# Modulation weights contracted by TensorE on column strips in four pieces, with the loads and the work of the beginning in a new order

**Profile.** The page is one execution under the profiler, slowest core; times in us unless marked ns, Lnnn a source line. Parts: engine busy times, 40 slices in busy tenths (PEclk is TensorE's granted clock), DMA queues, the critical chain, the costliest instruction groups (busy, mean ns, idle before and its releaser), DMA issues. The chain is left out here.

```text
span 876.5 us, 13099 instructions
## 1 busy us (share of the span) xinstructions
PE 837.7 (96%) x4781; PEld 661.6 (75%) x4781; DVE 609.5 (70%) x712; ACT 471.5 (54%) x861; POOL 476.7 (54%) x363
## 2 busy tenths in 40 slices
PE   2799899999999999999999999999999999999997
PEld 2578687777877777876777777778788888887885
DVE  3888863798694897776887857996401265697775
ACT  7677333876345776436855437754454641333452
POOL 6053665455564545563454654666778712236884
PEclk9999999999999999999999999999999999999999
DMA  9912011102110120120121013151211561202222
GB/s 322 353 39 61 1 49 49 49 1 73 49 49 25 49 70 4 49 73 17 32 73 34 17 49 121 51 166 49 73 48 54 208 207 48 85 25 97 97 96 96
DMA packets 75586, 68.11 MB, mean 78 GB/s; under 512 B 3652, under 2 KB 65156, under 8 KB 75524
## 3 DMA queue, kind: packets, MB, share of 16 engines
q1 hardware_dynamic: 75408, 67.25, 23.9%
q10 hardware_dynamic: 116, 0.03, 0.0%
HBM read 58.88 MB, written 8.39 MB: 77 GB/s over the span
## 5 line engine op out<-in xcount | busy, mean ns | idle before, releaser
L647 POOL TENSOR_TENSOR w_lo<-w_raw,w_hi 128x512 fp32r<-128x512 f32 x140 | 189.8, 1357 | 250.1 <-ACT w_hi L1225 249.1
L959 PE MATMUL pj<-b_hi,w_hi 128*128 128x512 f32 x712 | 298.9, 420 | 2.2 <-issue 1.3
L961 PE MATMUL pj<-b_hi,w_lo 128*128 128x512 f32 x712 | 279.6, 393 | 0.0
L960 PE MATMUL pj<-b_lo,w_hi 128*128 128x512 f32 x712 | 278.7, 391 | 0.0
L959 PEld LDWEIGHTS pj<-b_hi,w_hi 128*128 128x128 f32 x712 | 134.2, 189 | 43.7 <-issue 12.5
L961 PEld LDWEIGHTS pj<-b_hi,w_lo 128*128 128x128 f32 x712 | 134.0, 188 | 29.8
L960 PEld LDWEIGHTS pj<-b_lo,w_hi 128*128 128x128 f32 x712 | 134.6, 189 | 25.8 <-issue 3.1
L1225 ACT ACTIVATE w_hi<-w_raw 128x512 fp32r<-128x512 f32 x132 | 82.8, 627 | 54.8 <-PE pj L961 50.4
L628 POOL TENSOR_TENSOR w_raw<-w_raw,w_raw 128x512 f32<-128x512 f32 x66 | 94.6, 1433 | 3.5 <-DMA w_raw<-in_w_in 0.6
L708 POOL TENSOR_TENSOR wb_lo<-wb_raw,wb_hi 128x512 fp32r<-128x512 f32 x16 | 22.7, 1420 | 63.3 <-ACT wb_hi L1295 63.3
L1240 ACT ACTIVATE p<-sp,cols 128x1024 f32<-128x1024 f32 (+7 forms) x64 | 46.9, 738 | 0.8
(11 more groups left out here) (290 smaller groups left out, 1637.6 us busy)
## 6 DMA issues: line engine op xcount, KB each, us to landing
w_raw<-in_w_in SPq DMA_DIRECT2D x96, 256.0 KB, 4.0
x_in<-in_x SPq DMA_DIRECT2D x8, 512.0 KB, 7.6
ada<-in_w_ada SPq DMA_DIRECT2D x16, 256.0 KB, 7.0
ada<-in_w_ada SPq DMA_DIRECT2D x8, 512.0 KB, 7.9
ada_g<-in_w_ada SPq DMA_DIRECT2D x8, 512.0 KB, 3.7
res<-in_x SPq DMA_DIRECT2D x8, 512.0 KB, 4.0
out_x<-rows_o SPq DMA_DIRECT2D x7, 512.0 KB, 2.9
o_kepta<-oa SPq DMA_DIRECT2D x4, 512.0 KB, 6.2
```

What stands on the lines that cost most here:

```text
L647: pool.tensor_tensor(w_lo[slot(v)][:, :], raw[:, :], w_hi[slot(v)][:, :].bitcast(F32), ALU.subtract).then_inc(s_wlo, 1)
L959: pe.matmul(bank[:, :], wh, part(bh, kk), start=(fresh and kk == 0), stop=False, skip_group_check=True)
L960: pe.matmul(bank[:, :], wh, part(bl, kk), start=False, stop=False, skip_group_check=True)
L961: last = pe.matmul(bank[:, :], wl, part(bh, kk), start=False, stop=(kk == 3), skip_group_check=True)
```

**Old kernel.**

- median of 3 runs: 878.23 us (877.15 to 878.45)
- span of the profiled execution: 876.5 us
- TensorE matmul busy: 837.7 us (96%)
- VectorE busy: 609.5 us (70%)
- ScalarE busy: 471.5 us (54%)
- GpSimd busy: 476.7 us (54%)
- HBM read / written: 58.88 / 8.39 MB

**Task.**

```python
mod = jax.nn.silu(c) @ w_ada[l] + b_ada[l]
shift, scale, gate = jnp.split(mod, 3, axis=-1)
h = rms_norm(x, g_pre[l]) * (1.0 + scale[:, None, :]) + shift[:, None, :]
proj = h @ w_in[l]          # 1024 x 1024 by 1024 x 6144
# recurrence (HGRN2) and differential attention on columns of proj: o_a, o_b
y = sigmoid(ma) * (o_a @ w_branch_a[l]) + sigmoid(mb) * (o_b @ w_branch_b[l])
x = x + gate[:, None, :] * rms_norm(y @ w_out[l], g_post[l])
```

**Patch.** The scales and shifts now come in four pieces of two blocks. For each piece TensorE contracts `w_ada` directly: the stationary operand is one column of `silu(c)` repeated 32 times, the moving operand a 128 x 512 fp32 tile of `w_ada`, and the four tiles of a half piece go to four strips of 32 output partitions of the same bank. ScalarE copies the bank to `acc` with a factor 1/32, and the matmuls with the column of ones sum it over the partitions as before. VectorE no longer multiplies `w_ada`; it takes over part of the squares, evictions and scalings. The loads, the first products and the blocks have a new order, `c` is loaded and transposed before the other vectors, the activation functions' tables are touched early, and two matmuls on zeros (before's line 898) are gone.

```diff
@@ -128,7 +128,15 @@
 GATE_BUF = [0, 1, 0, 1, 0, 2, 0, 2]
 GATE_SUM_AT = [4 * ROUND_SLOTS + e for e in (12, 13, 23, 24, 27, 30, 33, 38)]
 GATE_AT = 4 * ROUND_SLOTS + 43
-PIECES = [(0, 2), (2, 4), (4, 8)]
+PIECES = [(2 * p, 2 * p + 2) for p in range(4)]
+GROUP = 4
+BLOCK_ORDER = [0, 1, 4, 5, 2, 3, 6, 7, 8, 9, 12, 13, 10, 11, 14, 15]
+AFFINE_ON_DVE = BLOCK_ORDER[:8]
+
...
@@ -219,12 +227,11 @@
         b_hi = [block_at(f"b_hi{m}", 4 * m, 2, F32R) for m in range(PROD)]
         b_lo = [block_at(f"b_lo{m}", 4 * m + 2, 2, F32R) for m in range(PROD)]
         b_raw = [block_at(f"b_raw{m}", 4 * m + 2, 2) for m in range(PROD)]
-        ADA_AT = [[8 + kk / 2 for kk in range(KT)], [12 + kk / 2 for kk in range(KT)],
-                  [4 + kk for kk in range(KT)]]
-        ada = [[block_at(f"ada{p}_{kk}", ADA_AT[p][kk], (b - a) / 4) for kk in range(KT)]
-               for p, (a, b) in enumerate(PIECES)]
+        ada = [[block_at(f"ada{p}_{kk}", (8, 12, 4, 40)[p] + kk / 2, 0.5) for kk in range(KT)]
+               for p in range(len(PIECES))]
         acc = block_at("acc", 36, 2)
...
@@ -504,16 +526,27 @@
                 sp_.dma_start(ada_g[z][:, :], w_ada[0, kk * P:(kk + 1) * P, 2 * D:3 * D]).then_inc(s_agl[z], 16)
 
             w_mod = w_ada[0, :, 0:2 * D].rearrange("k (z f) -> k z f", z=2)
-            for half in range(2):
+
+            def load_x(half):
+
                 for t in range(4 * half, 4 * half + 4):
                     sp_.dma_start(x_in[:, t * D:(t + 1) * D], x_v[t * P:(t + 1) * P, :]).then_inc(s_xl[t], 16)
-                load_half(half, 0)
-            for p, (a, b) in enumerate(PIECES):
+
+            def load_mod(p):
+
+                a, b = PIECES[p]
                 for kk in range(KT):
-                    if p == 2 and kk == 0:
-                        sp_.wait_ge(s_acc, KT)
                     sp_.dma_start(ada[p][kk][:, :].rearrange("p (z f) -> p z f", z=2),
-                                  w_mod[kk * P:(kk + 1) * P, :, a * P:b * P]).then_inc(s_ada[p % 2][kk // 2], 16)
+                                  w_mod[kk * P:(kk + 1) * P, :, a * P:b * P]).then_inc(s_ada[p][kk // GROUP], 16)
+
+            load_x(0)
+            load_half(0, 0)
+            load_mod(0)
+            load_half(1, 0)
+            load_x(1)
+            load_mod(1)
+            load_mod(2)
+            load_mod(3)
             for half in range(2):
                 load_half(half, 1)
             for n, t in enumerate((lambda_q1, lambda_k1, lambda_q2, lambda_k2)):
...
@@ -845,34 +879,50 @@
 
 
             pe.wait_ge(s_const, N_IDENT)
-            pe.wait_ge(s_small, 7 * 16)
-            pe.transpose(mod_bank[:, 0:VECS], vec_rows[0:VECS, :], ident[0:VECS, 0:VECS]).then_inc(s_vect, 1)
+            pe.wait_ge(s_cin, 16)
+            pe.transpose(mod_bank[:, 0:KT], vec_rows[0:KT, :], ident[0:KT, 0:KT]).then_inc(s_vect, 1)
+            pe.wait_ge(s_small, 6 * 16)
+            pe.transpose(by[:, KT:VECS], vec_rows[64:64 + VECS - KT, :],
+                         ident[64:64 + VECS - KT, 64:64 + VECS - KT]).then_inc(s_vect, 1)
 
...
+            def mod_rows(p, half):
+
+                if half == 0:
+                    if p:
+                        pe.wait_ge(s_mod, p)
+                    else:
+                        pe.wait_ge(s_silu, 1)
+                        pe.wait_ge(s_vec, 2)
+                pe.wait_ge(s_ada[p][half], 16 * GROUP)
+                for g in range(GROUP):
+                    kk = GROUP * half + g
+                    last = pe.matmul(mod_bank[32 * g:32 * g + 32, :], c_silu[:, kk:kk + 1].to_broadcast([P, 32]),
+                                     ada[p][kk][:, :], start=(half == 0), stop=(half == 1), skip_group_check=True)
+                if half:
+                    last.then_inc(s_adas, 1)
+
...
@@ -888,40 +938,60 @@
                 pe.matmul(bank, wh, part(b_lo[m], kk), start=False, stop=False, skip_group_check=True)
                 return pe.matmul(bank, wl, part(b_hi[m], kk), start=False, stop=last, skip_group_check=True)
 
-            for n in range(KT):
+            for n in range(4):
                 x_block(n)
-            pe.wait_ge(s_const, N_CONST)
-            pe.wait_ge(s_vec, 1)
+            mod_rows(0, 0)
+            x_block(4)
+            x_block(5)
+            mod_rows(0, 1)
+            x_block(6)
+            x_block(7)
             mod_columns(0)
-            pe.wait_ge(s_xt, KT)
-            for _ in range(2):
-                pe.matmul(first_banks[3][0], ident[:, :], sc[:, 0:HALF], start=True, stop=True)
-            for kk in range(4):
-                pe.wait_ge(s_bl, kk + 1)
+            evicted(pe, 3)
+            evicted(pe, 7)
+            for j2 in range(2):
+                for kk in range(2):
+                    pe.wait_ge(s_bl, blocks_done(0, 0, kk))
+                    for j in (2 * j2, 2 * j2 + 1):
+                        if kk == 0:
+                            pe.wait_ge(s_wlo, j + 1)
+                        first_product(j, 0, 0, kk)
+            mod_rows(1, 0)
+            for n in range(KT, KT + 4):
+                x_block(n)
+            mod_rows(1, 1)
+            for n in range(KT + 4, 2 * KT):
+                x_block(n)
+            mod_columns(1)
+            evicted(pe, 2 * KT - 1)
+            for kk in range(2):
+                pe.wait_ge(s_bl, blocks_done(0, 1, kk))
+                for j in range(3):
+                    first_product(j, 0, 1, kk)
+            mod_rows(2, 0)
+            mod_rows(2, 1)
+            for kk in (2, 3):
+                pe.wait_ge(s_bl, blocks_done(0, 0, kk))
                 for j in range(4):
-                    if kk == 0:
-                        pe.wait_ge(s_wlo, j + 1)
                     first_product(j, 0, 0, kk)
-                if kk == 0:
-                    mod_columns(1)
-                elif kk < 3:
-                    for n in range(4):
-                        x_block(KT + 4 * (kk - 1) + n)
-            mod_columns(2)
-            pe.wait_ge(s_xt, 2 * KT)
+                if kk == 2:
+                    mod_columns(2)
+            mod_rows(3, 0)
+            mod_rows(3, 1)
+            pe.wait_ge(s_bl, blocks_done(0, 1, 3))
             for j in range(4):
+                if j == 1:
+                    mod_columns(3)
                 if j == 3:
                     pe.wait_ge(s_mod, len(PIECES))
-                for kk in range(4):
-                    if j == 0:
-                        pe.wait_ge(s_bl, 4 + kk + 1)
+                for kk in range(4) if j == 3 else (2, 3):
                     last = first_product(j, 0, 1, kk)
                 last.then_inc(s_proj, 1)
             for j, th in ((0, 0), (1, 0), (0, 1), (1, 1)):
                 pe.wait_ge(s_wlo, 5 + j)
                 for kk in range(4):
                     if j == 0:
-                        pe.wait_ge(s_bl, 8 + 4 * th + kk + 1)
+                        pe.wait_ge(s_bl, blocks_done(1, th, kk))
...
@@ -1016,18 +1086,22 @@
 
         @block.scalar
...
+                act.activation(part(xq[kk // 4][half], kk % 4), xt_bank[n], ACT.Copy).then_inc(s_xta, 1)
+
+            def mod_out(p):
+
+                act.wait_ge(s_adas, p + 1)
+                act.activation(part(acc, p), mod_bank, ACT.Copy, scale=1.0 / 32).then_inc(s_acc, 1)
 
             HI_OF = ((M1, M7), (M2, M3))
...
+                    affine(BLOCK_ORDER[e])
+                    block_high(BLOCK_ORDER[e - 1])
+                block_high(BLOCK_ORDER[e1 - 1])
+
+            act.wait_ge(s_const, N_ONES)
+            act.activation(t_o, ones[:, 0:1], ACT.Sigmoid)
             square(0)
-            square(1)
             act.wait_ge(s_vec, 1)
             act.activation(c_sig, c_col, ACT.Sigmoid).then_inc(s_sigc, 1)
-            act.wait_ge(s_lb, 1)
-            act.activation(lb, lb_diff, ACT.Sigmoid).then_inc(s_sigc, 1)
-            act.activation(one_less_lb, lb_diff, ACT.Sigmoid, scale=-1.0).then_inc(s_sigc, 1)
+            square(1)
+            act.activation(t_o, ones[:, 0:1], ACT.Sqrt)
             square(2)
             square(3)
             root(0)
-            for t in range(4, NT):
-                square(t)
-            root(1)
-            act.wait_ge(s_rsq, 2)
+            scale_x(1)
+            scale_x(3)
             for n in range(4):
                 x_out(n)
-            scale_x(4)
-            x_out(4)
-            x_out(5)
+            mod_out(0)
+            block_high(0)
+            block_high(1)
+            square(4)
+            square(6)
+            root(1)
             scale_x(5)
-            x_out(6)
-            x_out(7)
-            act.wait_ge(s_mod, 1)
-            blocks(0, 2)
-            scale_x(6)
             scale_x(7)
-            act.wait_ge(s_mod, 2)
-            blocks(2, 4)
-            for n in range(KT, KT + 4):
+            x_out(10)
+            x_out(11)
+            block_high(4)
+            block_high(5)
+            mod_out(1)
+            for n in range(12, 16):
                 x_out(n)
```

(257 more changed lines are left out.)

26 lines of the change are left out of this document (14 added, 12 removed).

**After the run.** New time over old: 1.0037, so close to no change.

The changed kernel took 880.44 us (median; 879.98 to 882.79) against 877.51 us for the kernel before: a ratio of 1.0037, 95% interval 1.0023 to 1.0050, so about 3 us slower. Its profiled execution took 880.44 us, with a span of 878.9 us. TensorE is busy for 844.0 us (837.7 before), VectorE for 594.1 (609.5).

The account below looks back on a forecast made before the run. TensorE was taken to set the end, nearly never idle from the first product on. The terms -5.2 + 6 - 2 gave -1.2 us, and the forecast was 877.0 us, range 872.5 to 882.

Parts of the forecast that it names:

- the last term of my sum: Behind the first product: TensorE waits of 0.5 and 0.3 us and slow matmuls around 53 us (1 to 1.5 us) may go; -2 us.
- The gain ahead of the first product: Before TensorE's first product: earlier transposes and one 3.5 us chain replacing wait and zeros bring it from 31.02 to near 26; -5.2 us.
- The new work: TensorE behind the first product: six half pieces of about 1 us each, if four strips run together, give back 6 us.
- my strongest way to the slower side: Strips run one after another, 3.4 us per half piece; the sum is about 14 to 17 us worse, time about 893.
- The milder way to the slower side: Behind the first product: the late fourth piece delays VectorE's sums by 2 us and TensorE waits for them; 880 us.

**Why the prediction was wrong.**

I forecast 877.0 us, faster, with a range of 872.5 to 882; the kernel took 880.44, inside that range but the other way: slower by 0.35 to 0.37% (about 3.1 us) in two series.

**The main cause: the changed kernel leaves a gap in TensorE's work just ahead of the first product and no longer covers it.** The kernel before ran two matmuls on zeros there, at the lower clock, in time in which it had to wait anyway. The changed kernel drops them and still waits 2.62 us; the granted clock is then 0.57 from 27 to 31 us, and the first products pay with steps of 0.43 instead of 0.23 us, 1.56 us in all. Both sides were tried. With three matmuls on zeros put into that gap and nothing else edited, the slow steps were gone, the way from the first product to the second half of the first products fell from 37.19 to 35.86 us, and the ratio to the kernel before went from 1.0035 to 1.0009 (0.9999 to 1.0018): by the medians about 2.3 of 3.1 us, with about 1 to 3.7 us left open by the intervals (an estimate). The kernel before without its two lost 1.4 us (ratio 1.0016, 1.0006 to 1.0026), and its slow steps moved onto its first products. The Trainium skill describes the like for waits on DMA that are longer than this one, in "TensorE: Matmul & The Clock Gate", section "HAM oscillation — how this bites in real kernels": the clock drops during the wait and the next burst begins slow. The traces agree in that a slow stretch stands at the end of the gap: it begins 0.5 us behind the first product in one profiled execution (27.4 and 26.87 us) and 0.2 us ahead of it in another (26.3 and 26.50 us).

**The step that failed is the last term of my sum, -2 us.** It counted the slow matmuls around 53 us (1 to 1.5 us) and two short waits (0.8 us) as gone, and put nothing against them for the gap ahead of the first product, although the zeros that covered it went too. The slow matmuls near 53 us did go: the changed kernel has a clock of 1.00 from 50 to 65 us. But a slow stretch of 3.4 us came onto the products at 27.4 us. What slow steps cost the products up to their second half is 1.58 us before and 1.56 after, so this part of the term came out at nothing. Three pauses of the kernel before (steps of 0.87, 0.65 and 0.53 us instead of 0.23, the two waits among them) did go and gave 1.36 us. Together that is -1.4, not -2.

**The gain ahead of the first product was sized too large: 4.15 us, not 5.2.** The transposes started at 14.70 us (forecast 14.4, 16.63 before), and the first product came at 26.87 us, forecast near 26. My own parts (start at 14.4, transposes 5.5, strips and columns of ones 3, the chain behind them 3.5) add up to 26.4, so about half of the 1.05 us was lost in adding them up. The rest is no more than chance moves it: in three profiled executions with the same code ahead of the gap the first product came at 26.87, 26.50 and 25.97 us, with 1.94, 1.47 and 1.06 us for the first half piece.

**The new work was sized right: 1.0 us for a half piece, 5.7 us for the six behind the first product** (forecast 6). The four strips do overlap: with the tiles sent one after another over the whole array the eight half pieces took 28.5 us instead of 9.0 and the kernel 897.5 us. That was my strongest way to the slower side (893), and it isn't what happened. "TensorE: Matmul & The Clock Gate" of the Trainium skill, section "Measured speedup vs the span model", has 2.38 times for three column tiles; this case has 28.5 / 9.0, 3.2 times for four.

**Small steps where TensorE changes from one kind of matmul to another stood at nothing in my sum, and cost 1.24 us.** The eight transposed blocks behind the first product take 4.40 us instead of 3.40, now that they stand between the strips (0.24 us of it is a wait), and the other changes cost 0.24 us more in all. The sum to the start of the second half of the first products (first product, new work, slow steps, pauses, transposed blocks, other changes) is then -4.15 + 5.71 - 0.02 - 1.36 + 1.00 + 0.24 = 1.42 us, as the profile has it (64.06 against 62.64 us). In a second execution it was +0.9. The offset isn't absorbed at TensorE's wait near 97 us, which is 2.8 us in both kernels: VectorE, for which TensorE waits there, had its data from ScalarE, and ScalarE its banks from TensorE, so it came later by the same 1.4 us.

**My first explanation fell too.** I held that TensorE's new work is what costs, 5.8 us of it. With the contraction of three of the four pieces left out, the kernel gained only 2.3 us (879.07 us, ratio 1.0009). In its profile TensorE waited 2.5 us for ScalarE where it had waited 0.24, and two more stretches ran at half the clock, near 41 and 58 us; but that was one of its slowest executions (881.86 us). With zeros in the first gap as well, it gained 2.0 us more (877.42 us, ratio 0.9986, 0.9976 to 0.9997). Most of those executions had a granted clock of 0.997, too high for such extra stretches, and yet they took 876.4 to 877.6 us. So the new work costs about 2 us of time in this place, not 5.8, and the uncovered gap 1.3 us by the profile and 2.0 to 2.3 by the medians. The waits for ScalarE explain some 2.3 us of the difference; how much of the rest the clock gives back in a usual execution isn't shown.

**The milder way to the slower side, that the late fourth piece delays VectorE's sums and TensorE waits for them, isn't shown.** The sums did come later (they start at 67.6 us, 62.1 before), but VectorE still idled 1.9 us for ScalarE behind them (3.0 before), and TensorE waited for VectorE near 97 us as long as before, 2.8 us.

**What stays open.** Behind 700 us the offset grew by 0.8 and 0.5 us in the two profiles of the changed kernel, in part in short waits for GpSimd (0.23 us each); the kernel before without zeros shows 0.2 us of the same. Near 100 us some executions have one slow stretch and others two; where a second one stood, 1.15 us were added. And the profiled execution of the changed kernel with zeros was 0.7 us shorter than the profiled one of before, while its median was 0.5 us longer: single profiled executions of these kernels lie up to 2.8 us from their medians, so a term under 1 us can't be settled from one.

**What to carry to other kernels.**

A matmul that computes nothing is not waste if it stands in a gap that TensorE must wait through anyway: before counting its time as a gain, ask what the granted clock does to the work behind the gap. When work is moved onto or off the engine that sets the end, look in the windows for the granted clock and in the waits for the next engine before you price it at its duration. Here 5.8 us were worth about 2. And before you explain a median from a profile, compare the profiled execution's time and granted clock with those of the others: the slowest of ten shows stretches that most of them don't have.

**What the runs showed of the hardware.**

- With the contraction of three pieces left out, the profiled execution (881.86 us, one of the slowest of its ten) had three slow stretches in the first 65 us instead of one, each 3.4 us at 1.2 GHz and worth up to 1.7 us. Just ahead of the one near 41 us TensorE had idled 1.1 us and run eight records of one-column matmuls; in the changed kernel, with 0.24 us idle at that place, no slow stretch followed.
- The mean granted clock of an execution told its time in some kernels and not in others. With the contraction left out, 0.997, 0.993 and 0.989 went with 875.1, 877.9 to 879.4 and 881.7 to 881.9 us. In the changed kernel with zeros it was no guide: 0.994 went with 878.8 us and 0.997 with 879.7 to 880.9. Between kernels it told nothing either: the kernel before, at 0.990 to 0.994, is faster than the changed one at 0.992 to 0.995; one of its slow stretches falls on zeros.
- In three profiled executions with the same code ahead of the gap, the first half piece took 1.94, 1.47 and 1.06 us, as the full pace came later or earlier, and the first product came at 26.87, 26.50 and 25.97 us.
- The record of a matmul with 32 columns of weights is no shorter than that of one with 128 (mean 658 and 593 ns), and four of them on different strips take little more than one: 1.0 us for the four, against 28.5 / 32 = 0.89 us for each of those sent one after another.
